# A decoder step on one core: the prompt's attention cut into five steps at quarters of their own, its softmax scaling on ScalarE

### What does this kernel compute?

```python
a_q=rope(rms_norm(aq.reshape(B, T, H_A, DH_A), lp['q_norm']), pos),
a_k=rope(rms_norm(ak.reshape(B, T, H_A, DH_A), lp['k_norm']), pos),
...
def sparse_attend(q, k_sel, v_sel, sel, q_pos):
    s = jnp.einsum('bqhd,bqkhd->bqhk', q, k_sel).astype(jnp.float32) * (DH_A ** -0.5)
    valid = sel <= q_pos[None, :, None]
    s = jnp.where(valid[:, :, None, :], s, -jnp.inf)
    p = jax.nn.softmax(s, axis=-1).astype(v_sel.dtype)
    return jnp.einsum('bqhk,bqkhd->bqhd', p, v_sel)
```

### What was edited?

The hook `att` becomes five: scores, maximum, exponential, transposes, values, at +0, +1, +2, +6 and +8 quarters. ScalarE makes the inverse of the sum, as exp(-ln(sum)), and scales the probabilities, in place of VectorE's reciprocal and multiply. For the sample tokens' queries and keys ScalarE makes the norm while it copies them out, and VectorE multiplies with tables that hold gain and rotation together (new table `rope_s`). The tables are made at quarter 13 in place of 36, steps of the indexer move by a quarter or two (its sample part is a step of its own), 14 selection rounds keep two quarters of spacing and the other 18 follow at 1.5, and the merge comes at quarter 117 in place of 121.

```diff
-        at(13, "misc")
+        at(13, "misc", "tables")
         at(19, "idx_back")
-        at(21, "idx_score:1")
-        at(22, "gates")
-        at(23, "idx_score:2", "idx_sel:1")
+        at(20, "idx_score:1")
+        at(21, "idx_score:2", "idx_sel:1")
+        at(22, "idx_back_s")
+        at(23, "gates")
         at(31, "idx_score:3", "idx_sel:2")
-        at(36, "tables")
...
-        for g, quarter in (("aq", 55), ("ak", 70), ("av", 82), ("mq", 88), ("mk", 101)):
+        for g, quarter in (("aq", 70), ("ak", 82), ("av", 85), ("mq", 88), ("mk", 101)):
             at(quarter, f"samp:{g}")
-        for g, quarter in (("aq", 85), ("ak", 92)):
+        for g, quarter in (("aq", 72), ("ak", 84)):
             at(quarter, f"head_s:{g}")
             at(quarter + 6, f"back_s:{g}")
-        for i in range(H * NTT + 2):
-            at(57 + 3 * i, f"att:{i}")
-        for i in range(TOPK_S // 8):
-            at(56 + 2 * i, "rounds:1")
-        at(114, "ml_prep")
+        for i in range(H * NTT):
+            quarter = 57 + 3 * i
+            at(quarter, f"att_score:{i}")
+            at(quarter + 1, f"att_max:{i}")
+            at(quarter + 2, f"att_exp:{i}")
+            at(quarter + 6, f"att_turn:{i}")
+            at(quarter + 8, f"att_value:{i}")
+        for i in range(14):
+            at(57 + 2 * i, "rounds:1")
+        for i in range(TOPK_S // 8 - 14):
+            at(85 + 3 * i // 2, "rounds:1")
+        at(113, "ml_prep")
...
-        at(121, "sidx_merge")
+        at(117, "sidx_merge")
...
+                for h in range(H):
+                    m = nc.scalar.activation(sq_head[0:B, h], bank[0:B, h * DH:(h + 1) * DH], ACT.Square, accum_out=ss[:, h:h + 1])
+                S(m)
+                S(nc.scalar.activation(ss, ss, ACT.Ln, bias=epsc[0:B], scale=1.0 / DH))
+                S(nc.scalar.activation(ss, ss, ACT.Exp, scale=-0.5))
+                for h in range(H):
+                    m = nc.scalar.activation(dst[:, h * DH:(h + 1) * DH], bank[0:B, h * DH:(h + 1) * DH], ACT.Identity,
+                                             scale=ss[:, h:h + 1])
+                S(m, bank_read[0])
...
-            V(nc.vector.tensor_tensor(hs_tmp[:, 0], x, x, ALU.mult))
-            V(nc.vector.tensor_reduce(tiny[0:B, 20:24], hs_tmp[:, 0], AX, ALU.add), head_ss)
-            tab = [rope_ms[:, a].unsqueeze(1).to_broadcast([B, 4, DH // 2]) for a in range(2)]
-            vec_norm_rope(dve, x, hs_tmp[:, 0], hs_tmp[:, 1], x, (qg, kg)[g], tab, tiny[0:B, 20:24], rs_ready, g, B)
+            v = nc.vector
+            cos, sin = (rope_s[:, g, a].unsqueeze(1).to_broadcast([B, H, DH]) for a in range(2))
+            turned = x.rearrange("b h (a d) -> b h a d", a=2)[:, :, ::-1]
+            V(v.tensor_tensor(hs_tmp[:].rearrange("b h (a d) -> b h a d", a=2), turned,
+                              sin.rearrange("b h (a d) -> b h a d", a=2), ALU.mult))
+            V(v.tensor_tensor(x, x, cos, ALU.mult))
+            V(v.tensor_tensor(x, x, hs_tmp[:], ALU.add), rs_ready)
...
+        def act_att_exp(act, i):
+
+            n = (i % NTT + 1) * P
+            act.wait_ge(att_max, i + 1)
+            S(nc.scalar.activation(aw[:, i % 2, 0:n], aw[:, i % 2, 0:n], ACT.Exp, bias=acol(i, 1), scale=SCALE,
+                                   accum_out=acol(i, 2)))
+            S(nc.scalar.activation(acol(i, 3), acol(i, 2), ACT.Ln))
+            S(nc.scalar.activation(acol(i, 3), acol(i, 3), ACT.Exp, scale=-1.0))
+            S(nc.scalar.activation(aw[:, i % 2, 0:n], aw[:, i % 2, 0:n], ACT.Identity, scale=acol(i, 3)), att_p)
```

More of the change, by code:

```diff
@@ L129, in build @@
         rw = reg("rw", [P, 3, NTT, DH], 26976)
-        rope_g = reg("rope_g", [P, 2, 2, NTT, DH], 10368)
-        hs_tmp = reg("hs_tmp", [B, 2, NTT, DH], 5720)
-        sq_head = reg("sq_head", [P, NTT, DH], 6744)
+        rope_g = reg("rope_g", [P, 2, 2, NTT, DH], 5200)
+        rope_s = reg("rope_s", [B, 2, 2, DH], 10240)
+        hs_tmp = reg("hs_tmp", [B, H, DH], 11904)
+        sq_head = reg("sq_head", [P, NTT, DH], 11392)
         s_tok = reg("s_tok", [B, 3, MIX], 28512)
@@ L345, in build @@
         (misc_tok, gate_abs, gate_ln, iqT_ready, m_rot_ready, iwm_ready, rl_used, rl_ready, sg_full, ikc_full, rls_ready,
-         selB_ready, srow_ready, halves_ready, rows_found, rt_ready, rs_ready, head_x, head_ss, head_rstd,
+         selB_ready, srow_ready, halves_ready, rows_found, rt_ready, rs_ready, head_x,
          back_ready, sv_stored, stores, pidx_ready) = (sem(x) for x in (
              "misc_tok gate_abs gate_ln iqT_ready m_rot_ready iwm_ready rl_used rl_ready sg_full ikc_full rls_ready "
-             "selB_ready srow_ready halves_ready rows_found rt_ready rs_ready head_x head_ss head_rstd "
+             "selB_ready srow_ready halves_ready rows_found rt_ready rs_ready head_x "
              "back_ready sv_stored stores pidx_ready").split())
@@ L374, in pe_idx_back, with pe_idx_back_s @@
                 m.then_inc(bank_full[f % 2], 1)
+        def pe_idx_back_s(pe):
             bank = pe_bank(pe, 1)
@@ L484, in act_idx_back, with act_idx_back_s @@
                 act.sem_inc(iqT_ready, 1)
+        def act_idx_back_s(act):
             act.wait_ge(selB_ready, 1)
@@ L524, in act_sidx @@
             act.sem_inc(srow_ready, 1)
[L526 to L530, removed]
         def act_turn(act, name):
@@ L546, in act_samp @@
             dst = {"aq": sw[:], "ak": s_tok[:, 0], "av": sv[:], "mq": s_tok[:, 1], "mk": s_tok[:, 2]}[g]
-            S(nc.scalar.copy(dst, rd_bank(act, 0)[0:B, :]), bank_read[0])
-            if g in ("aq", "ak"):
+            if g not in ("aq", "ak"):
+                S(nc.scalar.copy(dst, rd_bank(act, 0)[0:B, :]), bank_read[0])
+            else:
+                bank = rd_bank(act, 0)
+                ss = tiny[0:B, 20:24]
+                for h in range(H):
[7 more added lines that the diff above has]
+                S(m, bank_read[0])
                 act.sem_inc(samp_turned, 1)
@@ L730, in vec_sidx_lookup @@
                 V(v.tensor_copy(rowf[:], acc), rows_found)
[L732 to L739, removed]
         def vec_tables(dve):
             v = nc.vector
-            dve.wait_ge(rl_ready, 4 * (NTT - 1))
             for g, gain in enumerate((qg, kg)):
@@ L751, in vec_tables @@
                 V(v.tensor_tensor(sin[:, :, 1], rope_m[:, :, 1], low, ALU.mult))
+                low, high = (gain[0:B, a * DH // 2:(a + 1) * DH // 2] for a in range(2))
+                for a, part in enumerate((low, high)):
+                    V(v.tensor_tensor(rope_s[:, g, 0, a * DH // 2:(a + 1) * DH // 2], rope_ms[:, 0], part, ALU.mult))
+                V(v.scalar_tensor_tensor(rope_s[:, g, 1, 0:DH // 2], rope_ms[:, 1], -1.0, high, ALU.mult, ALU.mult))
+                V(v.tensor_tensor(rope_s[:, g, 1, DH // 2:DH], rope_ms[:, 1], low, ALU.mult))
         def vec_head(dve, g, h):
@@ L783, in pe_hooks @@
                     pe_idx_back(pe)
+                elif what == "idx_back_s":
+                    pe_idx_back_s(pe)
                 elif what == "idx_score":
@@ L791, in pe_hooks @@
                     pe_sidx(pe)
-                elif what == "att":
-                    pe_att(pe, int(arg))
+                elif what == "att_score":
+                    pe_att_score(pe, int(arg))
+                elif what == "att_turn":
+                    pe_att_turn(pe, int(arg))
+                elif what == "att_value":
+                    pe_att_value(pe, int(arg))
                 elif what == "ml_prep":
@@ L815, in act_hooks @@
                     act_idx_back(act)
+                elif what == "idx_back_s":
+                    act_idx_back_s(act)
                 elif what == "idx_score":
@@ L823, in act_hooks @@
                     act_sidx(act)
-                elif what == "att":
-                    act_att(act, int(arg))
+                elif what == "att_exp":
+                    act_att_exp(act, int(arg))
+                elif what == "att_turn":
+                    act_att_turn(act, int(arg))
+                elif what == "att_value":
+                    act_att_value(act, int(arg))
                 elif what == "ml_prep":
@@ L837, in act_hooks @@
                     act_back(act, ("aq", "ak").index(arg[:2]), int(arg[2]))
-                elif what == "head_s":
-                    act_rms_small(act, tiny[0:B, 20:24], DH, head_ss, ("aq", "ak").index(arg) + 1, head_rstd)
                 elif what == "back_s":
@@ L858, in vec_hooks @@
                     vec_sidx_lookup(dve, 1, NPG)
-                elif what == "att":
-                    vec_att(dve, int(arg))
+                elif what == "att_max":
+                    vec_att_max(dve, int(arg))
                 elif what == "ml_prep":
@@ L880, in pool_hooks @@
                                              bass.IndirectOffsetOnAxis(ap=pidx[:, c:c + 1], axis=0)).then_inc(sg_full, 16)
-        (att_max, att_exp, att_p, p_turned, pv_done, k_row, k_used, rowT_ready, sp_max, satt_act, sp_ready, spT_ready, v_used,
```

(47 more changed lines are left out.)

### Where does the old version spend its time?

One profiled execution on the slowest core, in us unless ns is written; L12 is line 12 of the kernel. 1 busy time (PEld: TensorE's weight loads), 2 busy tenths in 40 slices (PEclk: granted clock), 3 DMA queues, 4 the chain that ended last, 5 costly groups with the idle time before them and its releaser, 6 DMA issues.

```text
span 1245.6 us, 19773 instructions
## 1 busy us (share of the span) xinstructions
PE 1100.2 (88%) x7798; PEld 964.9 (77%) x7798; DVE 571.0 (46%) x1048; ACT 485.3 (39%) x943; POOL 399.4 (32%) x200
## 2 busy tenths in 40 slices
PE   3999777758969969989789999789999999999997
PEld 3878676757844448779689766339999999998997
DVE  4469966776676765372222355603334334320000
ACT  5335354423345522422235533304454554533222
POOL 3412221211221225523222155303344343443441
PEclk9989899888877779889999999978999999999999
DMA  4323221121231246624511146621332323332332
GB/s 140 100 52 89 76 60 43 48 81 35 69 102 55 69 140 192 178 88 161 178 51 52 52 153 253 219 52 51 95 91 85 101 84 94 91 91 72 93 93 84
DMA packets 165330, 121.80 MB, mean 98 GB/s; under 512 B 7383, under 2 KB 154421, under 8 KB 164974
## 3 DMA queue, kind: packets, MB, share of 16 engines
q1 hardware_dynamic: 149536, 96.35, 25.7%
q10 hardware_dynamic: 12848, 14.08, 3.4%
q0 software_dynamic: 2880, 10.49, 3.0%
HBM read 111.81 MB, written 9.27 MB: 97 GB/s over the span
## 4 chain that ended last, share of the span: by engine, by line
PE 65%; DVE 16%; issue 9%; ACT 6%; DMA 2%; POOL 2%; ACTq 1%; DVEq 0%; POOLq 0%; SPq 0%
PE PS L243 42%; PE PS L2023 3%; PE PS L988 3%; DVE tk L647 1%; PE PS L2495 1%; DVE tiny L646 1%; PE PS L1983 1%; PE PS L1969 1%; PE PS L1458 1%; POOL wlo L1731 1%; PE PS L1289 1%; PE PS L1952 1%; PE PS L1029 1%; DVE sidx L683 1%; DMA ckv<-in_cache_mem_v 1%
## 5 line engine op out<-in xcount | busy, mean ns | idle before, releaser
L1731 POOL TENSOR_TENSOR wlo<-raw,whi 128x1024 fp32r<-128x1024 f32 x84 | 200.9, 2393 | 393.7 <-ACT whi L907 393.7
L243 PE MATMUL PS<-ahi,whi 128*128 128x260 f32 (+1 forms) x1408 | 298.4, 294 | 5.6 <-POOL wlo L1731 3.6
L243 PE MATMUL PS<-alo,whi 128*128 128x260 f32 (+1 forms) x1408 | 288.4, 287 | 0.0
L243 PE MATMUL PS<-ahi,wlo 128*128 128x260 f32 (+1 forms) x1408 | 288.2, 287 | 0.0
L907 ACT CAST whi<-raw 128x1024 fp32r<-128x1024 f32 x108 | 113.1, 1048 | 303.7 <-PE PS L243 255.3
L243 PEld LDWEIGHTS PS<-ahi,whi 128*128 128x128 f32 (+1 forms) x1408 | 223.4, 194 | 10.2 <-issue 9.2
L243 PEld LDWEIGHTS PS<-alo,whi 128*128 128x128 f32 (+1 forms) x1408 | 222.5, 193 | 0.0
L243 PEld LDWEIGHTS PS<-ahi,wlo 128*128 128x128 f32 (+1 forms) x1408 | 221.8, 192 | 0.0
L2875 POOL TENSOR_TENSOR wlo<-raw,whi 128x1024 fp32r<-128x1024 f32 (+1 forms) x31 | 73.9, 2383 | 256.7 <-ACT whi L2913 256.7
L2622 DVE SCALAR_TENSOR_TENSOR PS<-ub,cw,PS 128x512 f32<-128x512 f32 x44 | 33.2, 755 | 157.3 <-ACT PS L2600 157.3
L243 PE MATMUL PS<-gHi,whi 128*128 128x260 f32 x352 | 71.1, 283 | 0.0
(11 more groups left out here) (523 smaller groups left out, 1867.1 us busy)
## 6 DMA issues: line engine op xcount, KB each, us to landing
raw<-in_w_up SPq DMA_DIRECT2D x44, 512.0 KB, 3.8
raw<-in_w_in SPq DMA_DIRECT2D x30, 512.0 KB, 3.8
ckv<-in_cache_mem_v SPq DMA_DIRECT2D x8, 1024.0 KB, 5.6
raw<-in_w_down SPq DMA_DIRECT2D x16, 448.0 KB, 3.7
raw<-in_w_ck SPq DMA_DIRECT2D x8, 512.0 KB, 4.8
raw<-in_w_cv SPq DMA_DIRECT2D x8, 512.0 KB, 4.4
raw<-in_w_out SPq DMA_DIRECT2D x8, 512.0 KB, 4.1
ckv<-in_cache_mem_k ACTq DMA_DIRECT2D x4, 1024.0 KB, 8.2
```

Source lines behind the costliest of these rows:

```text
L243: ins = nc.tensor.matmul(out[0:m, half, 0:HALF], w[:, s, k, 0:m], x[:, k0 + k, half * HALF:(half + 1) * HALF], start=(first and k == 0 and ...
L1731: nc.gpsimd.tensor_tensor(wlo[:, s], raw[:, s], whi[:, s].bitcast(F32), ALU.subtract).then_inc(split_full[s], 1)
```

### How fast was the old version?

| | |
|---|---|
| time, median of 3 (lowest to highest) | 1250.96 us (1247.2 to 1255.25) |
| profiled execution: time, span | 1247.38 us, 1245.6 us |
| busy PE (matmul) | 1100.2 us (88%) |
| busy VectorE (DVE) | 571.0 us (46%) |
| busy ScalarE (ACT) | 485.3 us (39%) |
| busy GpSimd (POOL) | 399.4 us (32%) |
| chain that ended last | PE 65%, DVE 16%, issue 9%, ACT 6%, DMA 2%, POOL 2% |

### What was predicted before the run?

The prediction took a chain of latencies between PE and VectorE as the limit in the attention, neither engine saturated. Its terms, 22 + 6 + 5 + 3 = 36 us off 1251, gave 1215 us, between 1195 and 1239.

### What happened to the run time?

New time over old: 0.9604, so faster.

| | before | after |
|---|---|---|
| time, median (lowest to highest) | 1250.62 us (1247.2 to 1255.25) | 1200.26 us (1196.78 to 1208.18) |
| ratio, 95% interval | | 0.9604 [0.9547, 0.9661] |
| span of the profiled execution | 1245.6 us | 1198.8 us |
| PE busy | 1100.2 us (88%) | 1090.5 us (91%) |
| VectorE busy | 571.0 us | 553.2 us |

What follows compares the result with a forecast made beforehand.

Steps and rivals of the forecast that it cites:

- chain of latencies: Attention step: PE and VectorE wait in turn, each hook needing on PE what VectorE makes in that same hook.
- VectorE not saturated: From 160 to 310 us VectorE is busy only 102 of 150 us and waits 34.4 us before the masked maximum.
- one wait makes nearly all of PE's 38 us of idle time: From 160 to 310 us, PE's transposes waiting 33.4 us for VectorE's scaling explain nearly all its idle time.
- the scaling's leaving VectorE's queue: Attention: the scaling, 16 x 386 ns, no longer stands behind selection rounds on VectorE; ScalarE takes it.
- the steps' own quarters: Attention: each link gets its own quarters: scores, maximum one later, exponential two, transposes six, values eight.
- The term of 22 of 33.4 us for the attention: PE's wait for the scaling of the probabilities: 22 of its 33.4 us expected back.
- The third withheld: Rest of the 33.4 us wait, not counted as gain: VectorE would hold something up where later rounds are closer.
- ScalarE's extra work, about 16 us: Attention: ScalarE gets the scaling and two tiny activations a step, perhaps 16 us, beside about 39% busy.
- 6 us for the merge: Merge of the selected indices starts four quarters earlier; 6 of PE's 9.6 us wait for its rows expected back.
- 5 for the tables: Rotary tables move into a 10.1 us VectorE wait before the index scores, no longer delaying the first head: 5 us.
- 3 for the sample heads: Sample heads lose most of their VectorE work and PE's waits with it: 3 us.
- The other side, 1267 us: ScalarE's in-order queue waits for VectorE; PE stalls on the projection, about 1 us in 16 steps; slower given 0.06.

### Why was the prediction right, and where its sizes were off?

**The main cause is the distance between making and awaiting.** A hook is a place behind a quarter of the projection at which every engine runs its part of a step. Before, PE reached the transposes of a pair's probabilities in the same hook in which VectorE scaled them, behind its selection rounds, head rotations and sample heads, and VectorE could not run ahead, as its next maximum needed scores that PE issued behind those transposes. PE waited 33.4 us for the scaling, VectorE 31.3 us for the scores. The change moves the transposes to four quarters behind the exponential, and this wait is gone. That it is the distance was shown from both sides. With the attention step put back (one hook, VectorE scales, all else changed), and only the transposes and values then moved one hook later, the time goes from 1226.12 to 1202.09 us, though VectorE still scales in the same place. With the changed kernel's transposes moved from six quarters behind the scores to two, the quarter of the exponential, the time goes from 1200.26 to 1266.61 us. A short distance by itself doesn't fix the price: before, 7 of the 16 transposes waited for the scaling, those for which VectorE came late.

**The forecast: chain of latencies, VectorE not saturated, faster.** Right: 1200.26 us against a forecast of 1215 us in a range of 1195 to 1239; 50 us were won where 36 were added up. The reading that one wait makes nearly all of PE's 38 us of idle time from 160 to 310 us is close: six of the seven waits, 32.2 us, lie there. VectorE's busy time falls only from 571.0 to 553.2 us, and with the scaling left on VectorE in a quarter of its own the kernel took 1197.96 us, so taking the scaling off VectorE isn't what won.

**That the scaling's leaving VectorE's queue and the steps' own quarters both count.** Half right. Each of them alone is enough: with one hook but ScalarE scaling the kernel took 1202.74 us, with five steps but VectorE scaling 1197.96 us, and both lie within the changed kernel's four runs (1196.78 to 1208.18 us). What they share is that the scaling is placed a hook ahead of the transposes, and PE waits for the probabilities in neither. The prediction named the chain rightly and didn't see that any one loosening breaks it.

**The term of 22 of 33.4 us for the attention was too small.** The stretch from the first to the last scores gained 31.0 us, and with the attention step changed alone 36.1 us. The third withheld, because VectorE would hold something up where the rounds are packed closer, was not lost: PE waits for nothing of VectorE's in that stretch longer than 1.2 us. And a part of what was won is no wait: with about as many matmuls PE was busy 97.0 us in the stretch, 103.5 before, while its granted clock rose from 0.90 to 0.98 of 2.4 GHz. For these 6.5 us the prediction had no term.

**ScalarE's extra work, about 16 us.** Its two small activations take 203 ns each and the scaling 563 ns, 16 times, 15.5 us; it stayed off the path. The Trainium skill ("ScalarE: Activation LUTs", section on table sets) says that one set holds both exp and ln, so that their alternation needs no reload. The trace agrees: ScalarE loads a table twice in the whole run, neither time in the attention, and its Ln and Exp follow each other within 0.24 us.

**The smaller terms: 6 us for the merge, 5 for the tables, 3 for the sample heads.** They were added to the attention's as separate, but the parts overlap. The other parts alone, with the attention step left as it was, are worth 26 us (1226.12 us); the attention alone 40 us (1211.92 us); together 50 us. So the other parts bring 26 us by themselves and about 10 on top of the attention (50 less 40), where 14 were forecast. Ahead of the attention 9.5 us were won: PE's wait for the first rotated head (4.6 us) is gone, and the one of 4.1 us at the sample queries is at most 0.6 us with their transposes 15 quarters later, while its wait for the indexer's scores rose from 2.9 to 6.4 us. From the last scores to the looked-up rows 9.2 us were won, PE's wait there falling from 9.6 to 4.0 us. The sample heads are the mis-sized one: the two longest of PE's seven waits for the scaling, 8.6 and 9.3 of the 33.4 us, stood behind VectorE's preparation of the sample queries and of the sample keys, with one selection round after each, ahead of the scaling. PE's rows before, with the wait in brackets:

```profile
260.89 0.69 PE L1023 MATMUL PS<-ident,aw 128*128 128x128 f32 x2 [8.59 <-DVE aw L1067]
...
284.80 1.12 PE L1023 MATMUL PS<-ident,aw 128*128 128x128 f32 x4 [9.33 <-DVE aw L1067]
```

The chain before shows the first of them, the sample queries, from 249.73 us on (start, duration):

```profile
249.73 0.69 DVE hs_tmp L772
...
251.84 0.69 DVE sw L736
252.56 0.69 DVE sw L737
253.27 0.42 DVE hs_tmp L334
...
254.17 2.47 DVE hs_tmp L334
...
258.00 0.69 DVE svals L682
...
260.48 0.37 DVE aw L1067
...
260.89 0.69 PE PS L1023 x2
```

With the attention step left as it was and everything else changed, the wait for the scaling fell from 33.4 to 19.9 us with a longest of 3.3. How the 26 us divide between tables, heads and merge was read from the traces only, and no run took them apart.

**The other side, 1267 us, if PE stalls on the projection because ScalarE's queue waits for VectorE.** It didn't come, and no run showed it: neither with the change nor with the transposes moved close behind the exponential do the projection's own matmuls wait between 60 and 350 us. The latter run took nearly the same time, 1266.61 us, by another way: PE waited 48.9 us at the transposes for ScalarE's scaled probabilities. That the numbers agree is chance.

### What carries over to other kernels?

Where two engines that run their steps in a fixed order each show long waits for the other and neither is saturated, look for a step that one engine awaits in the same hook in which the other makes it; try moving the consumer one hook later before moving work between engines. One buffer more isn't always needed: here two sufficed. Don't add the gains of several changes that shorten the same wait, and don't withhold part of a wait without naming the new one that would take its place.

### What did the runs show of the hardware?

A wait of PE cost more than its length. With the transposes close behind the exponential, the stretch of the attention grew from 110.2 to 173.4 us, 63.2 us, while the waits for the probabilities in it came to 47.0 us (15 of the 16):

```profile
155.40:328.80 173.40, 122.16 (x764) 112.70 (x763) 85.59 (x201) 75.28 (x221) 27.04 (x12) 0.81 0.17 48
```

PE idled 51.2 us there against 13.2, and was busy 122.2 us against 97.0 with about as many matmuls (764 and 761): 38.0 of the 63.2 us are idle time and 25.2 us are longer matmuls. The granted clock was 0.81 against 0.98, that is, PE spent part of the stretch at the lower of its two levels (1.2 and 2.4 GHz), having stood idle some 3 us in every step.

A two-input VectorE instruction on 8 partitions took 2.47 us in place of 0.42 us where it met GpSimd's subtraction: the instruction at 254.17 us above began 0.16 us behind one of GpSimd's and ended 0.3 us after it:

```profile
254.01 2.34 POOL L2875 TENSOR_TENSOR wlo<-raw,whi 128x1024 fp32r<-128x1024 f32 x1 [6.78 <-ACT whi L2913]
```

The Trainium skill ("SBUF — State Buffer", section on SBUF's two sides) says that VectorE and GpSimd share a port pair that one of them locks for its whole instruction while the other waits; the trace agrees. Near the merge of the changed kernel two in a row, an addition and a plain copy, met two of GpSimd's subtractions on the way to the rows that PE waits for:

```profile
309.16 0.35 DVE srow L747
309.54 2.56 DVE srow L748
312.12 2.33 DVE rowf L750
```

```profile
309.44 4.86 POOL L949 TENSOR_TENSOR wlo<-raw,whi 128x1024 fp32r<-128x1024 f32 x2 [11.19 <-ACT whi L935]
```

Elsewhere the addition takes 0.42 us, and the copy took 0.29 us in the kernel before. By these durations the meeting costs 4.2 us, an estimate, about as much as PE still waits for the rows (4.0 us).
